# A two-layer diffusion trunk step: work moved between and within the queues of ScalarE, VectorE, GpSimd and TensorE

**Profiler page.** The page is one execution under the profiler, slowest core; times in us unless marked ns, Lnnn a source line. Parts: engine busy times, 40 slices in busy tenths (PEclk is TensorE's granted clock), DMA queues, the critical chain, the costliest instruction groups (busy, mean ns, idle before and its releaser), DMA issues.

```text
span 1582.8 us, 28632 instructions
## 1 busy us (share of the span) xinstructions
PE 1556.3 (98%) x11922; PEld 1507.5 (95%) x11922; DVE 985.4 (62%) x1820; ACT 626.4 (40%) x1149; POOL 486.9 (31%) x350
## 2 busy tenths in 40 slices
PE   7999999999999999999999999999999999999997
PEld 7999999989999999999999998889999999999997
DVE  5358677665784755565555886763584765556555
ACT  5323333334442344234235534652443334523442
POOL 0223313313322333243235253101333343324331
PEclk9999999999999999999999999999999999999999
DMA  9644333313233444344343121001222232223212
GB/s 327 201 134 145 121 120 108 101 40 120 81 121 123 132 132 134 121 133 147 96 159 133 34 80 61 28 1 54 80 69 66 67 106 68 81 67 106 69 54 80
DMA packets 133409, 162.22 MB, mean 102 GB/s; under 512 B 4640, under 2 KB 108064, under 8 KB 133280
## 3 DMA queue, kind: packets, MB, share of 16 engines
q1 hardware_dynamic: 132048, 159.34, 31.5%
q10 hardware_dynamic: 1232, 1.05, 0.2%
HBM read 156.44 MB, written 3.93 MB: 101 GB/s over the span
## 4 chain that ended last, share of the span: by engine, by line
PE 92%; DVE 4%; ACT 2%; DMA 1%; issue 1%; SPq 1%; POOL 0%; DVEq 0%; ACTq 0%
PE ps L638 59%; PE ps L1066 19%; PE ps L755 3%; PE ps L1244 2%; PE ps L1205 2%; PE ps L855 1%; PE ps L908 1%; PE ps L941 1%; DVE ps L1849 1%; PE ps L1219 1%; DVE hL L1860 1%; DMA raw<-in_even_w_in 1%; DVE ps L1839 1%; PE ps L937 1%; ACT wH L1286 0%
## 5 line engine op out<-in xcount | busy, mean ns | idle before, releaser
L1776 POOL TENSOR_TENSOR wL<-raw,wH 128x512 fp32r<-128x512 f32 x212 | 313.5, 1504 | 723.5 <-ACT wH L1286 563.1
L638 PE MATMUL ps<-fH,wH 128*128 128x320 f32 x1024 | 318.4, 311 | 0.2 <-DVE fL L2230 0.2
L638 PE MATMUL ps<-fH,wL 128*128 128x320 f32 x1024 | 316.2, 309 | 0.0
L638 PE MATMUL ps<-fL,wH 128*128 128x320 f32 x1024 | 316.2, 309 | 0.0
L1810 DVE SCALAR_TENSOR_TENSOR xT<-ps,modT,xT 128x192 f32<-128x192 f32 (+1 forms) x456 | 183.3, 434 | 192.6 <-PE ps L638 190.6
L1776 POOL TENSOR_TENSOR wL<-raw_high,wH 128x512 fp32r<-128x512 f32 x124 | 164.5, 1353 | 338.8 <-ACT wH L1298 209.6
L638 PE MATMUL ps<-hH,wH 128*128 128x320 f32 x704 | 221.5, 315 | 1.3 <-POOL wL L1776 0.9
L638 PE MATMUL ps<-hH,wL 128*128 128x320 f32 x704 | 218.2, 310 | 0.0
L638 PE MATMUL ps<-hL,wH 128*128 128x320 f32 x704 | 218.1, 310 | 0.0
L638 PEld LDWEIGHTS ps<-fH,wH 128*128 128x128 f32 x1024 | 192.3, 188 | 3.4 <-DVE xT L1810 1.2
L638 PEld LDWEIGHTS ps<-fL,wH 128*128 128x128 f32 x1024 | 192.3, 188 | 0.1
(11 more groups left out here) (252 smaller groups left out, 3051.2 us busy)
## 6 DMA issues: line engine op xcount, KB each, us to landing
ada<-in_ada_w SPq DMA_DIRECT2D x40, 1024.0 KB, 5.2
raw<-in_mlp_w SPq DMA_DIRECT2D x64, 512.0 KB, 3.7
raw_high<-in_mlp_w SPq DMA_DIRECT2D x64, 512.0 KB, 3.8
raw<-in_even_w_in SPq DMA_DIRECT2D x28, 512.0 KB, 6.2
pre_w<-in_ada_w SPq DMA_DIRECT2D x16, 512.0 KB, 9.0
raw<-in_odd_w_qkv SPq DMA_DIRECT2D x10, 512.0 KB, 3.6
raw<-in_even_w_out SPq DMA_DIRECT2D x8, 512.0 KB, 3.6
raw<-in_odd_w_o SPq DMA_DIRECT2D x6, 512.0 KB, 3.5
```

The source lines that it names most:

```text
L638: last = nc.tensor.matmul(ps[:, bank, 0:width], a_, b_, start=(k == 0 and p_ == 0), stop=(k == nk - 1 and p_ == 2))
L1776: last = nc.gpsimd.tensor_tensor(wL[:, at % 4, cs], raw(t)[:, j, cs], wH[:, at % 4, cs].bitcast(F32), ALU.subtract)
```

**Starting point.**

- time, median of 3 runs: 1584.62 us (1584.42 to 1584.67)
- profiled execution: its time, its span: 1584.67 us, 1582.8 us
- TensorE matmuls busy: 1556.3 us, 98% of the span
- VectorE busy: 985.4 us, 62%
- ScalarE busy: 626.4 us, 40%
- GpSimd busy: 486.9 us, 31%
- chain of waits that ended last: TensorE 92%, VectorE 4%, ScalarE 2%

**Task.**

```python
for layer in range(DEPTH):
    m = jax.nn.silu(cond) @ ada_w[layer] + ada_b[layer]            # six shifts, scales, gates
    h = rmsnorm(x, norm_g[layer, 0]) * (1 + sc1) + sh1
    if layer % 2 == 0:
        u_val, u_gate, q, k, v, g = jnp.split(h @ w_in, idx, axis=-1)
        conv_out = silu(layernorm(depthwise_conv31(u_val * sigmoid(u_gate))))
        ret_out = silu(g) * layernorm(bi_retention(q, k, v))       # 4 heads, both directions
        y = jnp.concatenate([conv_out, ret_out], axis=-1) @ w_out
    else:
        q, k, v = gqa_project(h, w_qkv, q_g, k_g)                  # 8 query heads, 2 key heads, RMS norm
        q, k = apply_rope(q, cos, sin), apply_rope(k, cos, sin)    # latent tokens
        y = blocked_attention(q, concat(cache_k, k), concat(cache_v, v)) @ w_o
    x = x + g1 * y
    h = rmsnorm(x, norm_g[layer, 1]) * (1 + sc2) + sh2
    x = x + g2 * (jnp.square(jax.nn.relu(h @ mlp_w1[layer])) @ mlp_w2[layer])
y = rmsnorm(x, final_g)
```

**Modification.** It moves work; nothing is computed in another way.

- The weight remainders of the third tile of each MLP go from VectorE to GpSimd.
- In the joint query and key projection, the group of three (4, 5, 6) becomes a group of two and one by itself.
- The last turn of queries on TensorE stands after the fifth token tile of the last projection tile, was after the fourth; ScalarE's copies of these queries stand after that tile and after the split of weight tile `T_WO + 1`. One square root for the rotary step stands one token tile later.
- The split of `T_WO + 1` on ScalarE goes from steps 8 and 9 of attention to before attention.
- VectorE's sums over channels stand after all retention remainders, were between them; one residual add stands before a reciprocal, was after.
- In attention, VectorE writes a head's remainder before it copies the fifth transpose, was after.

```diff
-DVE_LO = (T_GATE, T_GATE + 1, T_HEADS + 2, T_HEADS + 8, T_MLP0 + 2, T_MLP1 + 2)
+DVE_LO = (T_GATE, T_GATE + 1, T_HEADS + 2, T_HEADS + 8)
...
-                for ns in ((0, 1), (2, 3), (4, 5, 6), (7, 8), (9,)):
+                for ns in ((0, 1), (2, 3), (4, 5), (6,), (7, 8), (9,)):
...
-                        4: {4: [lambda: turn_queries(2)]}, 5: {3: [lambda: turn_queries(3)]}}[t])
+                        4: {4: [lambda: turn_queries(2)]}, 5: {4: [lambda: turn_queries(3)]}}[t])
...
-            ROPE_STD_AT = {(2, 3): 1, (3, 1): 2, (4, 0): 3, (5, 0): 4}
-            TURNED_AT = {(2, 4): 0, (3, 2): 1, (4, 1): 2, (5, 0): 3, (5, 3): 4}
+            ROPE_STD_AT = {(2, 3): 1, (3, 1): 2, (4, 0): 3, (5, 1): 4}
+            TURNED_AT = {(2, 4): 0, (3, 2): 1, (4, 1): 2, (5, 0): 3}
...
-                if t < 5:
-                    split(T_QKV + t + 2, G_QKV + 5 * (t + 1))
+                split(T_QKV + t + 2, G_QKV + 5 * (t + 1))
+            turned_out(4)
...
-                if n in (8, 9):
-                    split(T_WO + 1, G_QKV + 30, (n - 8,))
...
-            for n in range(1, 6):
-                retention_lo(n)
-            channel_sum(1)
-            channel_sum(2)
-            for n in range(6, 16):
-                retention_lo(n)
-            channel_sum(3)
+            for n in range(1, 16):
+                retention_lo(n)
+            dve.wait_ge(conv_done, 4 * WIDTH)
+            for src, cs in compact(0):
+                other = dict((c.start, s) for s, c in compact(1))[cs.start]
+                last = nc.vector.tensor_tensor(cst[:, 0, cs], src, other, ALU.add)
+            last.then_inc(cn_sum, 1)
...
-            for n in range(5, 9):
+            for n in range(5, 10):
                 wr(n)
             dve.wait_ge(cstd_done, 1)
             nc.vector.reciprocal(cmp_[:, 0, :], cmp_[:, 0, :]).then_inc(crec_done, 1)
...
-            for n in range(9, 13):
+            for n in range(10, 13):
                 wr(n)
...
-                        hidden(0, {5: [lambda: weight_lo(t0 + 2)]})
+                        hidden(0, {})
...
                 att_normalise(n)
+                if n - 1 in VALUES_AT:
+                    att_lo(VALUES_AT[n - 1])
                 if n > KVH:
                     att_last_out(n - KVH - 1)
-                if n - 1 in VALUES_AT:
-                    att_lo(VALUES_AT[n - 1])
```

More of the change, by code:

```diff
@@ L2114, in compact @@
                 return ((cacc[:, ch, 0:LAT], slice(0, LAT)), (cacc[:, ch, LAT + PAD:CW], slice(LAT, T)))
[L2117 to L2123, removed]
+            for n in range(1, 16):
[5 more added lines that the diff above has]
+            last.then_inc(cn_sum, 1)
+            for ch in (2, 3):
+                dve.wait_ge(cn_sum, ch - 1)
                 for src, cs in compact(ch):
-                    last = nc.vector.tensor_tensor(cst[:, 0, cs], first[cs.start] if ch == 1 else cst[:, 0, cs], src, ALU.add)
+                    last = nc.vector.tensor_tensor(cst[:, 0, cs], cst[:, 0, cs], src, ALU.add)
                 last.then_inc(cn_sum, 1)
-            for n in range(1, 6):
-                retention_lo(n)
-            channel_sum(1)
-            channel_sum(2)
-            for n in range(6, 16):
-                retention_lo(n)
-            channel_sum(3)
             dve.wait_ge(cn_sum, 3)
```

**Outcome.** Slower: a run takes 1.1% more time than it did.

The changed kernel took 1602.01 us (median of 4 runs, 1599.8 to 1603.25), the kernel before, run beside it, 1584.64 us: a ratio of 1.0108, 95% interval 1.0091 to 1.0126. It is slower by 17.4 us; 1592.0 us was predicted, with 1595.5 us as the upper end.

A forecast was written before the change was run, and what follows sets the result against it. The prediction took TensorE to bound the kernel nearly everywhere, busy for 1556.3 of 1582.8 us. Terms of +2.5, +2.1 and +2.8 us, the rest 0, summed to +7.4 us: 1592.0 us, range 1587.5 to 1595.5 us.

The forecast's parts named there:

- have slack: Weight remainders on GpSimd, channel sums and earlier residual add: claimed to cost 0.
- GpSimd's remainders would be ready in time: Weight remainders moved to GpSimd: wanted some 4 us after their copies, so priced at 0.
- The three parts that were priced: Joint projection +2.5 us, start of attention +2.1 us, swap in attention +2.8 us; sum +7.4 us.
- The joint projection's group of three: Joint projection: chunks end near 909 us either way, the split-off group's 2.88 us of matmuls come after; +2.5 us.
- The start of attention: Before the scores: ScalarE's two weight copies and query copies come in between, TensorE's transposes ahead are saved; +2.1 us.
- The swap in attention: Attention: with VectorE's copy behind the low half, the fifth transpose starts later; +0.4 us, seven times, +2.8 us.
- The waits of TensorE in the kernel before: Whole kernel before: TensorE's waits sum to about 21 us, some 10 in the first 60 us; little to win.

**Why the prediction was wrong.**

**The direction was right, the size was less than half: 7.4 us forecast, 17.4 us measured.** The step that failed is the one that put the weight remainders, the channel sums and the earlier residual add at 0, because they "have slack". With the channel sums back in their old place and the weight remainders back on VectorE the kernel took 1592.31 us against 1602.01 us (ratios to the kernel before of 1.0050 and 1.0108). The residual add costs nothing indeed: with it moved and the sums put back, the stage from the end of retention to the first MLP's norm took 70.13 us, as against 70.12 us before.

**The main cause: VectorE's operations were put beside GpSimd's, and there they take about three times as long.** Behind the retention remainders the channel sums meet GpSimd's remainders of the next weight tile: operations of 0.44 us on average took 1.48 us, the sums were ready at 352.6 us, TensorE wanted them at 349.6 us, waited 3.1 us and then ran at half clock for 5.8 us, which cost another 2.8 us; the stage grew by 6.05 us. With GpSimd made to wait until the sums were done, and nothing else altered, the four slow operations took 1.82 us instead of 5.93 us and the kernel 1597.7 us instead of 1602.01 us. So the place in the queue is not what costs; what runs at that time on the other engine is.

**The same in the second MLP, for 4.4 us.** The prediction asked whether GpSimd's remainders would be ready in time, and they were: TensorE did not wait for one there. It did not ask what they do to VectorE meanwhile. GpSimd worked from 1176.8 to 1188.2 us almost without a gap, VectorE's squares and remainders of the hidden layer went from 0.49 us to 1.4 to 1.6 us, and TensorE waited 2.3 us for them and fell to half clock. With that tile back on VectorE the second MLP took 460.64 us, 460.61 us before, and the kernel 1596.22 us. That the overlap is the cause here too is read from these rows and from the sums; no run held GpSimd back in this stage. The first MLP lost only 0.15 us: there VectorE's next square came 4.0 us after GpSimd's start (456.83 and 460.82 us), in the second 2.8 us, so that in the first MLP GpSimd's tile, done at 461.87 us, met one square and no more. TensorE has modulation products to do in between there, about 1.0 us each.

**What the traces say of the mechanism.** Beside GpSimd an operation of 128x128 and one of 128x512, 0.28 and 0.69 us alone, took 1.35 to 1.67 us, nearly alike, and GpSimd's operations took 1.5 us instead of 1.3 us: each seems to wait for one whole operation of the other engine, and how large the operation is hardly matters. The residual add, with one input from PSUM, kept its 0.99 us beside GpSimd. The Trainium skill states this in "SBUF — State Buffer", section "Who interferes with whom": a VectorE instruction with two SBUF inputs contends with a GpSimd instruction that reads SBUF, the port is an exclusive lock, and the later one blocks until the other has finished. The traces agree, with those numbers; which engine holds what is not seen in them. The scaling of the sums, whose one tensor input lies in SBUF, was slowed as well, to 1.47 us from 0.49 us, so in these rows two inputs are not a condition.

**It could be read from the kernel before.** There the scaling of the sums took 1.47 us beside GpSimd, 0.49 us alone in the changed kernel, and a remainder of the hidden layer took 1.63 us at 1169.21 us, during GpSimd's run of 1167.95 to 1173.25 us, with 0.49 us as its usual time. The prediction passed over both. Two remainders on VectorE, then GpSimd, kernel before:

```profile
1167.32 0.49 DVE L2230 TENSOR_TENSOR fL<-fs,fH 128x320 fp32r<-128x320 f32 x1
1169.21 1.63 DVE L2230 TENSOR_TENSOR fL<-fs,fH 128x320 fp32r<-128x320 f32 x1 [1.40 <-ACT fH L1559]
...
1167.95 5.30 POOL L1776 TENSOR_TENSOR wL<-raw_high,wH 128x512 fp32r<-128x512 f32 x4 [25.22 <-ACT wH L1286]
```

**The three parts that were priced came out at 8.0 us, 7.4 us forecast.** They were all that was left when the sums and the weight remainders were put back: 1592.31 us, 8.2 us above the 1584.13 us of the kernel before beside it.
- The joint projection's group of three, split into a group of two and one by itself: forecast +2.5 us, +2.2 us measured. VectorE's chunks set the pace of 1.3 us, TensorE waits at each, and the third group's matmuls come after.
- The start of attention, with the weight split and the last query copies now ahead of the scores: forecast +2.1 us, the scores began 1.8 us later. The prediction's own terms, 2.1 us of weight copies and 1.5 us of query copies less 1.1 us of transposes, come to 2.5 us and not 2.1 us; and the 0.56 us that it read as the distance from the last copy is the time that TensorE sat idle, while the copy ended 0.13 us before the scores. Another 2.2 us were lost between there and the steady steps; the forecast had none. TensorE waited 2.3 us for the first exponentials (1.6 us before), and it was granted 0.80 of its clock from 992 to 1000 us, behind a wait of 2.5 us. How much that costs varied: the stage from the projection's third tile to the end of attention took 135.3 us in the changed kernel and 134.1 us in two of the other runs, where the clock fell earlier.
- The swap in attention, where VectorE writes a head's remainder ahead of the copy that the fifth transpose waits for: forecast 0.4 us seven times, measured 0.27 us in every four steps, 1.9 us for seven. The transpose does wait for the copy, for 0.26 us, and the wait for the head's remainder that stood behind it goes.

So the sum of the three was near in part by luck, with misses on both sides, and the terms that were put at 0 made 10.6 us of the 18.1 us between the two traces. The waits of TensorE in the kernel before, put at about 21 us with some 10 us in the first 60 us, are 19.0 and 8.7 us by the list of waits; nothing hangs on this.

**What to carry to other kernels.**

Before an operation is moved in VectorE's queue, or work is handed to GpSimd, lay the timelines of the two engines side by side at the new place: an operation that reads its tensors from SBUF took about 1.5 us there, in place of 0.3 to 0.7 us, and the row of one that already stands beside GpSimd shows it. "The result is ready in time" is half the question; the other half is whom the work slows while it runs. And where TensorE is otherwise never idle, a wait costs more than its length: here 3.1 us of waiting were followed by 2.8 us lost to the lower clock, and in another run, behind the same wait, by about 1.5 us.

**What the runs showed of the hardware.**

Behind a wait of 3.1 us TensorE ran at half clock instead of full, and for 5.8 us its matmuls came every 0.27 us instead of 0.147 us; with the second MLP's remainders put back, the same wait of 3.07 us was followed by 2.8 us of this; after waits of 1.6 and 0.8 us in the second MLP the same happened for 3.3 us (1187.8 to 1191.1 us). The waits of 0.3 us at each chunk in the projection, with TensorE otherwise busy, left the clock at 1.00 from 905 to 915 us. Beside GpSimd's operations on SBUF, VectorE's additions of 0.28 and 0.69 us took 1.35 to 1.67 us, its scaling 1.47 us instead of 0.49 us, and its residual add, with one input in PSUM, 0.99 us for two as without.
